# First mixer of a two-layer trunk: filler products dealt out in four pieces a head, and each output divided right behind its denominator

### What does this kernel compute?

```python
m_t = jnp.maximum(m_inter, jnp.max(dmat, axis=-1))
s = jnp.einsum('bhtd,bhjd->bhtj', qc, kc) * jnp.exp(dmat - m_t[..., None])
num = w_inter[..., None] * (qc @ C) + jnp.einsum('bhtj,bhjv->bhtv', s, vc)
den = w_inter * jnp.einsum('bhtd,bhd->bht', qc, n) + jnp.sum(s, axis=-1)
hc = num / jnp.maximum(jnp.abs(den), jnp.exp(-m_t))[..., None]
...
hs = _rmsnorm(h_f + h_b, head_g)             # both directions added, per head
y = _merge_heads(hs) * jax.nn.sigmoid(o)
return y @ w_out
```

### Which lines change?

`M_FILL`, products of filler behind output i, is a dictionary now. The totals of the heads (144, 144, 96, 48) are as before. On VectorE `finish(n)` stands right behind the three denominator instructions of the same output; before, it came behind the first denominator instruction of the next output.

```diff
-M_FILL = ((16, 16, 16, 8, 8, 16, 16, 0, 8, 8, 8, 24),) * 2 + ((8, 8, 8, 4, 4, 8, 8, 0, 8, 8, 8, 24),
-                                                            (8, 8, 8, 4, 10, 10, 0, 0, 0, 0, 0, 0))
+M_FILL = ({1: 48, 4: 48, 8: 24, 10: 24},) * 2 + ({1: 24, 4: 24, 8: 24, 10: 24}, {1: 24, 4: 24})
...
-                        fill(M_FILL[h][i])
+                        fill(M_FILL[h].get(i, 0))
...
                         if after_scores:
-                            finish(n - 1)
                             split_gate(0, h + 1)
...
                         largest()
-                        if i and not after_scores:
-                            finish(n - 1)
                         inverse()
+                        finish(n)
...
-                    finish(12 * h + 11)
```

### What does the profiler show before the change?

How to read it: one execution, slowest core, us unless ns; L and a number is a source line. 1 busy time by engine, 2 the same in 40 slices (tenths; PEclk the granted TensorE clock), 3 DMA queues, 4 the chain that set the end, 5 groups by cost and what they waited for, 6 DMA issues and landing times.

```text
span 1696.1 us, 26564 instructions
## 1 busy us (share of the span) xinstructions
PE 1673.1 (99%) x9882; PEld 1639.7 (97%) x9882; DVE 1270.9 (75%) x2336; ACT 868.7 (51%) x1670; POOL 199.9 (12%) x228
## 2 busy tenths in 40 slices
PE   7999999999999999999999999999999999999998
PEld 7999989999999999999999999999999999999998
DVE  6874555369789898989488868533888888888875
ACT  5534556244555555555455547641445555555553
POOL 4101111620000000000200024344000000000003
PEclk9999999999999999999999999999999999999999
DMA  5320001502213131212332100150131212122112
GB/s 176 125 70 31 26 26 51 177 13 88 75 45 105 38 112 38 88 50 88 94 125 67 58 26 26 50 174 31 44 100 45 81 63 88 63 65 86 63 63 88
DMA packets 109006, 123.82 MB, mean 73 GB/s; under 512 B 4752, under 2 KB 105168, under 8 KB 108624
## 3 DMA queue, kind: packets, MB, share of 16 engines
q1 hardware_dynamic: 107824, 122.07, 21.8%
q10 hardware_dynamic: 1056, 0.07, 0.0%
HBM read 112.69 MB, written 9.44 MB: 72 GB/s over the span
## 4 chain that ended last, share of the span: by engine, by line
PE 83%; DVE 12%; ACT 2%; issue 2%; DMA 0%; POOL 0%; DVEq 0%; SPq 0%; ACTq 0%; POOLq 0%
PE bank L571 82%; DVE xT L2019 4%; DVE w_lo L1970 3%; DVE raw L1955 1%; DVE s_tmp L1958 1%; DVE s_tmp L1952 1%; ACT u_five L1372 0%; DVE raw L1982 0%; DMA xs<-in_x_prompt_dram 0%; PE bank L1036 0%; ACT w_hi L1313 0%; PE bank L1247 0%; PE bank L713 0%; DVE y_fin L2758 0%; PE bank L905 0%
## 5 line engine op out<-in xcount | busy, mean ns | idle before, releaser
L571 PE MATMUL bank<-y_parts,w_hi 128*128 128x384 f32 x1992 | 514.7, 338 | 0.7 <-DVE y_parts L1989 0.5
L571 PEld LDWEIGHTS bank<-y_parts,w_hi 128*128 128x128 f32 x1992 | 360.0, 188 | 3.7 <-DVE y_parts L1989 1.2
L571 PE MATMUL bank<-h_hi,w_hi 128*128 128x384 f32 x1040 | 353.2, 340 | 2.5 <-ACT o_gate L1281 1.1
L571 PE MATMUL bank<-h_lo,w_hi 128*128 128x384 f32 x1040 | 350.6, 337 | 0.0
L571 PE MATMUL bank<-h_hi,w_lo 128*128 128x384 f32 x1040 | 350.6, 337 | 0.0
L571 PE MATMUL bank<-y_parts,w_lo 128*128 128x384 f32 x984 | 331.1, 336 | 0.0
L1313 ACT CAST w_hi<-raw 128x512 fp32r<-128x512 f32 (+1 forms) x420 | 225.8, 541 | 154.0 <-PE bank L571 153.7
L1970 DVE TENSOR_TENSOR w_lo<-raw,w_hi 128x512 fp32r<-128x512 f32 (+1 forms) x420 | 241.4, 586 | 74.8 <-ACT w_hi L1313 73.3
L571 PEld LDWEIGHTS bank<-h_hi,w_hi 128*128 128x128 f32 x1040 | 195.4, 188 | 5.7 <-ACT o_gate L1281 2.1
L571 PEld LDWEIGHTS bank<-h_lo,w_hi 128*128 128x128 f32 x1040 | 195.5, 188 | 0.6
L571 PEld LDWEIGHTS bank<-h_hi,w_lo 128*128 128x128 f32 x1040 | 195.5, 188 | 0.3
(11 more groups left out here) (313 smaller groups left out, 2888.8 us busy)
## 6 DMA issues: line engine op xcount, KB each, us to landing
raw<-in_ffn_w_gu_dram SPq DMA_DIRECT2D x44, 1024.0 KB, 5.1
raw<-in_ffn_w_down_dram SPq DMA_DIRECT2D x40, 512.0 KB, 3.4
raw<-in_gla_w_in_dram SPq DMA_DIRECT2D x12, 1024.0 KB, 5.3
raw<-in_mlstm_w_in_dram SPq DMA_DIRECT2D x11, 1024.0 KB, 5.3
x_keep<-xT SPq DMA_DIRECT2D x2, 3072.0 KB, 9.7
xT<-x_keep SPq DMA_DIRECT2D x8, 768.0 KB, 7.6
raw<-in_mlstm_w_out_dram SPq DMA_DIRECT2D x4, 1024.0 KB, 5.5
raw<-in_gla_w_out_dram SPq DMA_DIRECT2D x4, 1024.0 KB, 6.6
```

The lines of the kernel that those rows point to most:

```text
L571: return nc.tensor.matmul(out, lhsT, rhs, start=start, stop=stop, skip_group_check=chained)
```

### How long did it take before?

| What | Before |
|---|---|
| median of 3 runs | 1697.41 us (1697.05 to 1698.61) |
| profiled execution, its own time | 1698.1 us |
| its span in the trace | 1696.1 us |
| TensorE busy | 1673.1 us, 99% |
| VectorE busy | 1270.9 us, 75% |
| ScalarE busy | 868.7 us, 51% |
| granted TensorE clock, mean | 0.999 |
| chain that ended last | TensorE 83%, VectorE 12%, ScalarE 2%, issue 2% |

### What did the forecast say?

TensorE was taken to bound the first mixer (busy 34.59 of 34.60 us in head 2). New waits of 2.6 us less 1 us won make it 1.6 us longer: 1699.0 us, range 1695.8 to 1702.0.

### What happened to the run time?

The edit hardly moved the run time (+0.15%).

The changed kernel takes 1699.97 us (median of 20 runs, 1699.26 to 1701.22), the kernel before 1697.6 us in the same comparison: ratio 1.0015, 95% interval 1.0009 to 1.0021. It is slower by about 2.4 us. One of the 20 runs of the kernel before took 4293.82 us, which moves neither the median nor the ratio. The profiled execution took 1700.09 us, with a span of 1698.0 us.

The account below looks back on a forecast made before the run.

Parts of the forecast that it names:

- 2.6 us of new waits: First mixer: about 1 us at the start of heads 1 and 2, plus 0.1 to 0.2 us at a few outputs.
- Main cause: Start of heads 1 and 2: first maxima product waits for VectorE, 3.1 us chain against 2.2 us cover, about 1 us each.
- No cost of going from an output to filler: TensorE, first mixer: switching from outputs to filler costs nothing visible, so fewer changes between the two kinds bring nothing.
- Waits for banks within a run of outputs: Outputs without filler between wait for their bank; division takes 1.2 us, output 3 covers output 4, output 7 may wait 0.15 us.
- 1 us in all: Waits that go: about 0.5 us before head 0's second filler piece and a few tenths in each head.
- 0.1 to 0.2 us at a few outputs: Small new waits at a few outputs, counted within the 2.6 us beside the waits at the starts of heads 1 and 2.
- No slack later to take it back: After the first mixer, TensorE has no slack to recover the 1.6 us by which it was forecast to grow.

### Why was the prediction right, and where its terms were off?

The prediction was 1699.0 us, in a range from 1695.8 to 1702.0, with no difference over 0.2% as the likeliest case; measured were 1699.97 us against 1697.6 us, 0.15% slower (0.09 to 0.21%). It forecast 2.6 us of new waits less 1 us of waits won. By the traces, from start to start against the steps of undisturbed work (0.2175 us for a record of an output), the new waits are 3.8 us and the waits won 1.4 us; so both terms were too small, and their errors partly cancel.

**Main cause: right.** The changed kernel is slower because no filler stands behind the last output of a head any more. The first maxima product of the next head (which spreads its row terms for ScalarE) then waits until VectorE has divided that output and multiplied five weights. TensorE reaches its filler 1.09 us late in head 1 and 1.09 us late in head 2, 2.18 us together. The prediction had about 1 us in each, from a chain of 3.1 us against 2.2 us of cover; in the trace of head 1 the chain takes about 3.2 us, from the end of output 11 by its steps (194.88) to the maxima product (198.07). Two runs show that this wait is the cause. With half of the last piece of filler put behind the last output, in heads 0 and 1, the kernel took 1698.2 us; with the maxima product moved behind the piece of filler instead, and all pieces as changed, it took 1698.37 us. In both the delay at the start of heads 1 and 2 falls from 1.09 us to 0.36 and 0.33 us in the one and to 0.25 us in the other.

**No cost of going from an output to filler: borne out, to about 0.1 us in all.** The kernel before changed between the two kinds eleven times in each of heads 0 to 2 and six times in head 3, and the prediction took this to be free because the records of an output and the filler behind it add up with nothing left over. The waits named here account for the change of the stretch to 0.1 us, so next to nothing is left that fewer changes could have saved.

**Waits for banks within a run of outputs: small, as forecast, for the pair as made.** Outputs 2, 3 and 4 ran in 3.64 us without a gap. Outputs 5 to 7 of head 0 lost 0.24 us (18 records took 4.32 us; without a wait 17 x 0.217 + 0.38 = 4.08 us), where 0.15 us was forecast. This holds only because the division moved too: with the four pieces and the division in its old place the kernel took 1716.29 us, with 24 weight loads waiting for divisions. Alone, the division in its new place took 1696.81 us, and its stretch of the mixer was 0.66 us shorter.

**Mis-sized: "1 us in all" of waits won.** It is 1.38 us. In head 0 the filler behind output 0 used to wait 0.51 us for ScalarE: from output 0 to the second product of filler it took 1.06 us (161.64 to 162.70) where the steps give 0.55 us.

```profile
162.48 0.38 PE L571 MATMUL bank<-w_hi,h_hi 128*128 128x256 f32 x1 [0.24 <-ACT qkv L1276]
```

Output 4 had waited 0.28 us in head 2 and 0.27 us in head 3, and output 7 of head 3 with the product behind it 0.32 us; the waits at output 4 are gone in the run with the division alone as well, whose heads 2 and 3 are 0.28 and 0.32 us shorter.

**Mis-sized: "0.1 to 0.2 us at a few outputs".** This term stood for 0.6 us, what the 2.6 us leave beside 2 us at the heads' starts. The runs show 1.61 us: the 0.24 us above and three losses that the prediction did not see singly:

- Head 3, 0.73 us: behind output 7, TensorE waits for the low part of the output weights. From output 7 to the second product of the output projection it takes 2.82 us (286.81 to 289.63), where the steps give 2.09 us. VectorE makes this low part in one instruction behind output 6. No filler stands behind output 5 now to give it time, the division of output 6 stands ahead of it, and the instruction itself took 1.66 us in place of 1.21 us.

```profile
286.81 1.91 PE L570 MATMUL bank<-qkv,decay 128*128 128x257 f32 x8
289.18 0.61 PE L570 MATMUL bank<-y_parts,w_hi 128*128 128x384 f32 x2 [0.46 <-DVE w_lo L2358]
289.63 0.34 PE L570 MATMUL bank<-y_parts,w_lo 128*128 128x384 f32 x1
```

- Heads 1 and 2, 0.19 us each: by the program the scores behind output 7 wait for two VectorE instructions that take the turned outputs out of banks 2 and 3; in head 1 these end at 218.57 and the scores start at 218.72. No filler stands behind output 6 now, and its division stands ahead of these two as well. Output 7 to scores went from 1.74 us (215.41 to 217.15) to 1.93 us (216.79 to 218.72).
- Head 3, 0.26 us: its second output waits for the division of the last output of head 2 (1.73 us from output 0 to the second product of filler, 269.96 to 271.69, where the same work takes 1.47 us undisturbed, 262.77 to 264.24).

The new waits come to 2.18 + 0.24 + 0.73 + 0.38 + 0.26 = 3.79 us; less the 1.38 us won that is 2.41 us, and the stretch grew by 2.32 us. That these three losses come from the places named is read from the traces and the program; no run took one of them away alone.

**"No slack later to take it back": right.** The stretch of the mixer grew by 2.32 us and the median by 2.37 us.

### What carries over to other kernels?

On an engine that was already 99% busy, filler won nothing by the size of its pieces; what it won came from where it stood. So look for the dependences that it covers, at the seams of the loop above all: the last output of one head and the first products of the next. Before work is taken from such a place, add up the chain on the other engine (here division and five weights, 3.2 us) against what stays between (2.2 us). Where a second engine works in order, put an instruction that frees a buffer directly behind what it needs; queued behind an instruction that needs the next product, it made 24 weight loads wait, and the kernel took 18.7 us longer. But count what it pushes back: here it stands ahead of two other instructions that TensorE needed.

### What was not expected of the hardware?

The split of the output weights on VectorE, of one shape in both kernels, took longer when GpSimd worked beside it. The timeline of VectorE and GpSimd before, head 3 (`w_lo` is the low part of the weights):

```profile
284.64 1.21 DVE L2361 TENSOR_TENSOR w_lo<-raw,w_hi 128x1024 fp32r<-128x1024 f32 x1
285.35 2.35 POOL L2856 TENSOR_TENSOR y_parts<-ht,y_parts 128x384 fp32r<-128x384 f32 x2 [24.75 <-ACT y_parts L1296]
...
290.39 1.97 POOL L2856 TENSOR_TENSOR y_parts<-ht,y_parts 128x384 fp32r<-128x384 f32 x2 [2.70 <-ACT y_parts L1296]
```

The same after:

```profile
287.05 2.96 POOL L2852 TENSOR_TENSOR y_parts<-ht,y_parts 128x384 fp32r<-128x384 f32 x2 [24.42 <-ACT y_parts L1295]
287.47 1.66 DVE L2358 TENSOR_TENSOR w_lo<-raw,w_hi 128x1024 fp32r<-128x1024 f32 x1
```

Where VectorE started first, its instruction took 1.21 us and GpSimd's pair 2.35 us; where GpSimd was already at work, VectorE's took 1.66 us and the pair 2.96 us, against 1.97 us for a pair with no split beside it. The later start thus cost VectorE 0.45 us on a path that TensorE waited for. The Trainium skill, "SBUF — State Buffer", section "SBUF: two separate sides", says that a VectorE operation with two SBUF inputs and a GpSimd operation that reads SBUF lock a shared port pair against each other, first come first served. By that rule, VectorE's split, begun 0.42 us into a GpSimd instruction of 0.98 us (half of 1.97), would wait 0.56 us and take 1.21 + 0.56 = 1.77 us (an estimate); the trace roughly agrees, with 1.66 us. The other traces fit the same order. With the division alone VectorE started 0.45 us ahead, and its instruction took 1.22 us and GpSimd's pair 2.62 us. With the four pieces alone it started 1.14 us into the pair, and took 1.90 us beside 1.95 us. No run was made for it, so the cause stays argued.
